# Mixer projections as three fp32r passes, with split weights formed on ScalarE and VectorE

## The edit

The mixer's products also become three fp32r passes. `hT` becomes `hTh` and `hTl`, and the mixed rows become `mixAh`/`mixAl` and `mixTh`/`mixTl`: the high part is written by ScalarE, the rest by VectorE. A layer's weights are divided into 28 units, four to a piece, of 1024 columns a partition (560 in B). For each unit ScalarE writes the high part and VectorE the rest into one of four slots (`mixw`, three of them in the ring's space above 48 KB, and `mixw3`). TensorE waits for both in each unit, and a slot is written again when TensorE is done with it. GpSimd forms no rest. A ring slot of the mixer now has 16 KB a partition and is free when the last rest of its piece is formed. To make room the arena's tiles share space, and the experts' activations share that of `hTh` and `hTl`. The diff is cut to its core.

```diff
-ARENA = 22300
+ARENA = 20300
...
+M_K, M_Q, M_B, M_X, M_G, M_A, M_L, MIX_UNITS = 0, 4, 8, 12, 16, 20, 24, 28
+MSLOTS = 4
+MIX_AT = 4096
...
+        mixw = ring_scope.enter_context(nc.sbuf_tensor("mixw", [P, MSLOTS - 1, 2, D], F32R))
+        ring_scope.close()
         ring = sb("ring", [P, SLOTS, SLOT])
+        mixw3 = sb("mixw3", [P, 2, D], F32R)
         xs = sb("xs", [P, NT, D])
-        xn = sb("xn", [P, NT, D])
-        hT = sb("hT", [P, KD, SEQ])
+        hTh = sb("hTh", [P, KD, SEQ], F32R)
...
+        mixAh = mixed_scope.enter_context(nc.sbuf_tensor("mixAh", [P, HPG, SEQ], F32R))
+        mixAl = mixed_scope.enter_context(nc.sbuf_tensor("mixAl", [P, HPG, SEQ], F32R))
...
+        def piece_range(p):
+
+            i = p % (MIX_PIECES + FFN_PIECES)
+            if i < MIX_PIECES:
+                return (i + 1) % SLOTS * MIX_AT, MIX_AT
+            return (0, 2, 1)[(i - MIX_PIECES) % SLOTS] * SLOT, SLOT
+
         def piece_at(p):
-            return ring[:, p % SLOTS, :]
+            a, n = piece_range(p)
+            return ring.rearrange("p s n -> p (s n)")[:, a:a + n]
+
+        def mix_high(n):
+            return mixw3[:, 0, :] if n % MSLOTS == MSLOTS - 1 else mixw[:, n % MSLOTS, 0, :]
+
+        def mix_rest(n):
+            return mixw3[:, 1, :] if n % MSLOTS == MSLOTS - 1 else mixw[:, n % MSLOTS, 1, :]
+
+        def mix_shape(w, n):
+
+            if n < M_B:
+                return w.rearrange("p (k n) -> p k n", k=2)
+            if n < M_X:
+                return w[:, 0:2 * W_KW].rearrange("p (k n) -> p k n", k=2)
+            return w.rearrange("p (k n) -> p k n", k=KD) if n < M_A else w
+
+        def mix_piece(n):
+            return (0, 1, 2, 4, 5, 6, 7)[n // 4]
+
+        def mix_source(l, n):
+
+            p = l * (MIX_PIECES + FFN_PIECES) + mix_piece(n)
+            i = n % 4
+            if n < M_X:
+                return ring3(p, KD, W_KW if n >= M_B else 512)[:, 2 * i:2 * i + 2, :]
+            return ring3(p, KD, 512)[:, :, i * P:(i + 1) * P] if n < M_A else ring3(p, 4, D)[:, i, :]
+
+        def rest_name(l, n):
+
+            return "mwl_ready", MIX_UNITS * l + n + 1
+
+        def high_unit(eng, l, n):
+
+            if n % 4 == 0:
+                wait_piece(eng, l * (MIX_PIECES + FFN_PIECES) + mix_piece(n))
+            used = MIX_UNITS * l + n - MSLOTS + 1
+            if n >= MSLOTS:
+                eng.wait_ge(S["munit_used"], used)
+            eng.activation(mix_shape(mix_high(n), n), mix_source(l, n), ACT.Copy).then_inc(S["mwh_ready"], 1)
+
+        def rest_unit(eng, l, n):
+
+            eng.wait_ge(S["mwh_ready"], MIX_UNITS * l + n + 1)
+            eng.tensor_tensor(mix_shape(mix_rest(n), n), mix_source(l, n), mix_shape(mix_high(n), n).bitcast(F32), ALU.subtract)\
+               .then_inc(S[rest_name(l, n)[0]], 1)
...
-                    return [("ks_done", l + 1), ("q_done", 2 * l + 2), ("kw_done", 2 * l + 2), ("cmph_done", l + 1),
-                            ("lrux_done", 2 * l + 2), ("lrug_done", 2 * l + 2), ("outa_done", 4 * l + 4), ("outl_done", 4 * l + 4)][i]
+                    if i == 3:
+                        return [("cmph_done", l + 1)]
+                    n = 4 * (0, 1, 2, 0, 3, 4, 5, 6)[i] + 3
+                    return [rest_name(l, n)] if i != 4 else [rest_name(l, n - 1), rest_name(l, n)]
...
+            def room(p):
+
+                a, n = piece_range(p)
+                names = dict()
+                for q in range(max(p - 5, 0), p):
+                    b, m = piece_range(q)
+                    if q == p - SLOTS or (a < b + m and b < a + n):
+                        names.update(freed(q))
+                if a + n > SLOTS * MIX_AT and p < MIX_PIECES + SLOTS:
+                    names["munit_used"] = MIX_UNITS
+                for name, count in names.items():
+                    sp.wait_ge(S[name], count)
 
...
+                for n in range(3):
+                    high_unit(act, l, n)
                 norm_turned(2 * l, R_G1 + 8 * l)
-
-                act.wait_ge(S["kc_done"], L)
-                act.activation(kcraw, bank[0][:, :].rearrange("p (t d) -> p t d", t=NT), ACT.Copy).then_inc(S["kc_raw"], 1)
-                act.wait_ge(S["ks_done"], L)
-                ks = bank[2][:, :].rearrange("p (t d) -> p t d", t=NT)
+                for n in range(3, 7):
+                    high_unit(act, l, n)
+                act.wait_ge(S["munit_used"], MIX_UNITS * l + M_Q)
+                act.activation(kcraw, bank[4][:, :].rearrange("p (t d) -> p t d", t=NT), ACT.Copy).then_inc(S["kc_raw"], 1)
+                high_unit(act, l, 7)
+                ks = bank[5][:, :].rearrange("p (t d) -> p t d", t=NT)
                 act.activation(sqk[:, :, 0, :], ks[:, :, 0:P], ACT.Square).then_inc(S["k_sq"], 1)
                 act.activation(vv[:, :, 0, :], ks[:, :, P:2 * P], ACT.Copy).then_inc(S["v_ready"], 1)
+                for n in range(8, 11):
+                    high_unit(act, l, n)
+                act.wait_ge(S["munit_used"], MIX_UNITS * l + M_B)
...
+                    if i in (0, 1, 5, 6):
+                        high_unit(act, l, M_A + (0, 1, 0, 0, 0, 2, 3)[i])
...
+                high_unit(act, l, M_L)
+                high_unit(act, l, M_L + 1)
                 act.wait_ge(S["ysq_ready"], L)
                 for m in range(NC_LRU):
-                    act.activation(mixT[:, m, :], xc[:, m, :], ACT.Copy,
+                    act.activation(mixTh[:, m, :], xc[:, m, :], ACT.Copy,
                                    scale=par[:, R_OG + 8 * l + m:R_OG + 8 * l + m + 1]).then_inc(S["ymix_ready"], 1)
+                high_unit(act, l, M_L + 2)
+                high_unit(act, l, M_L + 3)
                 act.wait_ge(S["lsum_done"], L)
...
+                if n != 1:
+                    rest_unit(dve, n // 2, 0)
+                for k in range(KD):
+                    dve.wait_ge(S["hT_high"], KD * n + 2 * (k // 2 + 1))
+                    dve.scalar_tensor_tensor(hTl[:, k, :], bank[4 * (n % 2) + k // 2][:, (k % 2) * SEQ:(k % 2 + 1) * SEQ],
+                                             par[:, row + k:row + k + 1], hTh[:, k, :].bitcast(F32),
+                                             ALU.mult, ALU.subtract).then_inc(S["hT_rest"], 1)
+                    if n != 1 and k == 3:
+                        rest_unit(dve, n // 2, 1)
...
+                for n in range(2, 7):
+                    rest_unit(dve, l, n)
...
+                def att_out_rest(p):
+
+                    t = ROWS[p]
+                    dve.wait_ge(S["osq_done"], 2 * l + p + 1)
+                    for hh in range(HPG):
+                        g = R_OA + HPG * l + hh
+                        dve.scalar_tensor_tensor(mixAl[:, hh, t * P:(t + 1) * P], bank[4 + p][:, hh * P:(hh + 1) * P],
+                                                 par[:, g:g + 1], mixAh[:, hh, t * P:(t + 1) * P].bitcast(F32),
+                                                 ALU.mult, ALU.subtract).then_inc(S["att_rest"], 1)
...
+                rest_unit(dve, l, M_X + 3)
...
+                rest_unit(dve, l, M_G)
...
+                    if i < 3:
+                        rest_unit(dve, l, M_G + 1 + i)
...
+                    if i == 4:
+                        att_out_rest(0)
+                    if i in (2, 3, 5, 6):
+                        rest_unit(dve, l, M_A + (0, 0, 0, 1, 0, 2, 3)[i])
                     if i == 7:
                         inverse(1, 2, 3)
-                        x_add(0, 0, 0)
+                att_out_rest(1)
+                x_add(0, 0, 0)
                 dve.wait_ge(S["mult_ready"], L)
                 for m in range(NC_LRU):
                     dve.tensor_tensor_scan(tt[:, m, :], aa[:, m, :], ii[:, m, :], 0.0, ALU.mult, ALU.add)\
                        .then_inc(S["scan_ready"], 1)
                 x_add(0, 0, 1)
                 inverse(2, 3, 4)
+                rest_unit(dve, l, M_L)
+                rest_unit(dve, l, M_L + 1)
+                for m in range(NC_LRU):
+                    dve.wait_ge(S["ymix_ready"], 4 * l + m + 1)
+                    dve.scalar_tensor_tensor(mixTl[:, m, :], xc[:, m, :], par[:, R_OG + 8 * l + m:R_OG + 8 * l + m + 1],
+                                             mixTh[:, m, :].bitcast(F32), ALU.mult, ALU.subtract).then_inc(S["ymix_rest"], 1)
+                rest_unit(dve, l, M_L + 2)
+                rest_unit(dve, l, M_L + 3)
                 for c in range(2):
                     x_add(0, 1, c)
                 inverse(3, 0, 2)
...
+                def high_ready(n):
+
+                    pe.wait_ge(S["mwh_ready"], MIX_UNITS * l + n + 1)
+
+                def rest_ready(n):
+
+                    name, count = rest_name(l, n)
+                    pe.wait_ge(S[name], count)
+
+                def project(n, outs):
+
+                    high, rest = mix_shape(mix_high(n), n), mix_shape(mix_rest(n), n)
+                    high_ready(n)
+                    for i in range(2):
+                        k = 2 * (n % 4) + i
```

(112 more changed lines are left out.)

184 lines of the change are left out of this document (90 added, 94 removed).

## The computation

```python
for l in range(DEPTH):
    h = rms_norm(x, norm1_g[l])
    proj = h @ w_in[l]                       # 1024 x 2328
    (lru_x, lru_gate, q, kc, vc, ksl, vsl, kwn, vwn, gts) = jnp.split(proj, split_at, axis=-1)
    y_lru = lru_group(lru_x, lru_gate, ...)  # conv, gates, scan, gelu
    y_att = nsa_group(q, kc, vc, ksl, vsl, kwn, vwn, ...)
    mix = jnp.concatenate([rms_norm(y_lru, out_norm_g[l, :D_LRU]),
                           rms_norm(y_att, out_norm_g[l, D_LRU:])], axis=-1)
    x = x + mix @ w_out[l]                   # 1024 x 1024
    h = rms_norm(x, norm2_g[l])
    f = swiglu(h, ...) if l % 2 == 0 else moe_swiglu(h, ...)
    x = x + f
```

## The kernel as it stood

| | |
|---|---|
| median of three runs | 1290.17 us (1288.27 to 1290.18) |
| profiled execution | 1289.8 us, span 1288.0 us |
| TensorE (PE) busy | 1237.3 us, 96% |
| VectorE (DVE) busy | 938.8 us, 73% |
| ScalarE (ACT) busy | 847.9 us, 66% |
| GpSimd (POOL) busy | 139.8 us, 11% |
| mean granted TensorE clock | 0.985 |

### One profiled run, no edit

How to read it: one execution, slowest core, us unless ns; L and a number is a source line. 1 busy time by engine, 2 the same in 40 slices (tenths; PEclk the granted TensorE clock), 3 DMA queues, 4 the chain that set the end, 5 groups by cost and what they waited for, 6 DMA issues and landing times.

```text
span 1288.0 us, 18996 instructions
## 1 busy us (share of the span) xinstructions
PE 1237.3 (96%) x6560; PEld 1021.6 (79%) x6560; DVE 938.8 (73%) x1302; ACT 847.9 (66%) x1164; POOL 139.8 (11%) x124
## 2 busy tenths in 40 slices
PE   5999989999979999999999999999999999999996
PEld 4687489999966765888888888888888888888885
DVE  1266355555422855799999999998998998998995
ACT  3247254444421474778887887987887887888884
POOL 2004400000000063010110110200200200201000
PEclk9999979999989999999999999999999999999998
DMA  7551525555317316699999999999999999999993
GB/s 250 182 146 34 174 96 195 196 197 196 132 36 233 94 67 245 233 356 388 370 383 376 377 385 367 381 384 372 380 386 364 386 384 367 374 397 362 367 389 88
DMA packets 120174, 357.12 MB, mean 277 GB/s; under 512 B 5377, under 2 KB 30137, under 8 KB 120132
## 3 DMA queue, kind: packets, MB, share of 16 engines
q1 hardware_dynamic: 115168, 346.24, 72.8%
q0 software_dynamic: 2928, 10.03, 2.9%
q10 hardware_dynamic: 2036, 0.29, 0.1%
HBM read 350.23 MB, written 6.30 MB: 277 GB/s over the span
## 4 chain that ended last, share of the span: by engine, by line
issue 56%; PE 31%; POOL 5%; DVE 3%; ACT 3%; ACTq 1%; POOLq 0%; DVEq 0%
PE bank L1432 6%; PE bank L1702 5%; PE bank L1590 4%; PE bank L1688 3%; PE bank L1438 3%; PE bank L1692 3%; PE bank L1689 3%; POOL stamp L585 2%; POOL out_dram L610 1%; PE bank L1486 1%; POOL xrow L592 1%; DVE arena L1084 0%; ACT arena L757 0%; DVE wl L1194 0%; ACT arena L723 0%
## 5 line engine op out<-in xcount | busy, mean ns | idle before, releaser
L1194 DVE TENSOR_TENSOR wl<-ring,wh 128x1024 fp32r<-128x1024 f32 (+2 forms) x576 | 636.5, 1138 | 60.5 <-ACT wh L892 40.4
L892 ACT ACTIVATE wh<-ring 128x1024 fp32r<-128x1024 f32 (+2 forms) x576 | 559.5, 988 | 128.7 <-PE bank L1787 125.1
L1782 PE MATMUL bank<-wh,xgh 128*128 128x512 f32 (+1 forms) x768 | 227.2, 377 | 1.4 <-DVE xgl L1338 1.4
L1787 PE MATMUL bank<-wl,xgh 128*128 128x512 f32 (+1 forms) x768 | 225.0, 374 | 0.0
L1784 PE MATMUL bank<-wh,xgl 128*128 128x512 f32 (+1 forms) x768 | 223.9, 373 | 0.0
L1787 PEld LDWEIGHTS bank<-wl,xgh 128*128 128x128 f32 x768 | 135.3, 188 | 25.9
L1784 PEld LDWEIGHTS bank<-wh,xgl 128*128 128x128 f32 x768 | 134.9, 188 | 26.3
L1782 PEld LDWEIGHTS bank<-wh,xgh 128*128 128x128 f32 x768 | 134.3, 188 | 25.6 <-DVE xgl L1338 1.6
L1223 DVE TENSOR_TENSOR wl<-ring,wh 128x1024 fp32r<-128x1024 f32 x66 | 80.2, 1225 | 69.6 <-ACT wh L838 69.6
L838 ACT ACTIVATE wh<-ring 128x1024 fp32r<-128x1024 f32 x66 | 69.3, 1059 | 76.7 <-PE bank L1692 57.1
L1782 PE MATMUL bank<-wh,ehidTh 128*128 128x512 f32 x352 | 113.2, 395 | 0.0
(11 more groups left out here) (314 smaller groups left out, 1383.1 us busy)
## 6 DMA issues: line engine op xcount, KB each, us to landing
ring<-in_moe_w_gate_dram SPq DMA_DIRECT2D x32, 2048.0 KB, 8.6
ring<-in_moe_w_up_dram SPq DMA_DIRECT2D x32, 2048.0 KB, 8.9
ring<-in_moe_w_down_dram SPq DMA_DIRECT2D x32, 2048.0 KB, 9.3
ring<-in_moe_w_gate_dram SPq DMA_DIRECT2D x16, 1536.0 KB, 7.5
ring<-in_moe_w_up_dram SPq DMA_DIRECT2D x16, 1536.0 KB, 9.2
ring<-in_moe_w_down_dram SPq DMA_DIRECT2D x8, 3072.0 KB, 12.6
ring<-in_w_in_dram SPq DMA_DIRECT2D x8, 2048.0 KB, 7.9
ring<-in_ffn_w_gate_dram SPq DMA_DIRECT2D x11, 1024.0 KB, 5.5
```

Of the source, the lines that this page charges most:

```text
L892: act.activation(unit_in(wh, u), unit_source(u), ACT.Copy).then_inc(S["wh_ready"], 1)
L1194: dve.tensor_tensor(unit_in(wl, u), unit_source(u), unit_in(wh, u).bitcast(F32), ALU.subtract)\
L1782: mm(b[:, 0:hi - lo], high, h[:, lo:hi], start=first, stop=False, skip_group_check=True)
L1787: last = mm(b[:, 0:hi - lo], high, rest[:, lo:hi], start=False, stop=last_one, skip_group_check=True)
```

## Timing with the edit

Slower: a run takes 1.6% more time than it did.

The changed kernel took 1309.93 us in the median (1306.96 to 1312.57, four runs) against 1289.22 us, a ratio of 1.016 with a 95% interval of 1.0129 to 1.0192.

The account below looks back on a forecast made before the run. Both mixers were taken as held by TensorE, with VectorE and ScalarE carrying the loop's chain part of the time; 9 - 5 + 4 gave 8 us a layer, 16 in all: 1290 - 16 = 1274 us, range 1257 to 1291.

Parts of the forecast that it names:

- The saving on TensorE: A layer's mixer product columns: 95.5 us before and about 75.4 us after, 20 us less.
- Ahead of the loop: About 9 us of product time saved a layer, with mostly idle ScalarE and VectorE hiding the high parts and rests.
- I estimate a loop 5 us longer rather than shorter: Attention loop of each layer: added rests on VectorE make it 5 us longer despite cheaper products.
- 12 us of rests: Attention loop: about nine weight rests and the attention rests add some 12 us on VectorE.
- 12 us of free time: Attention loop: VectorE has 12 us free in 48, between waits.
- The sum: Whole kernel: 9 - 5 + 4, or 8 us a layer, 16 us in all, giving 1274 us.
- Behind the loop: Products save 5 to 6 us, scans come later, the recurrent output waits; about 4 us a layer are kept.
- near 1.2 us: Price of each of the 28 weight rests that a layer adds on VectorE.
- The expert stage stays as it is: The experts, more than half of the span, were to keep their time unchanged.
- strongest way to a slower kernel: Loop and behind: VectorE's queue order stalls TensorE, some 15 us a layer longer, clock 0.74, about 1300 us; slower 0.14.

## Afterwards

### Why the prediction was wrong

**The main cause.** The change was forecast at 1274 us (1257 to 1291) and took 1309.93. That is 20.7 us slower than the kernel before. What the change saved on TensorE was more than lost on VectorE, in the attention loop and behind it, in two ways that add up. First, the rests of the attention output stand in VectorE's queue ahead of a softmax step and of the scans, and wait there for ScalarE (5.43 and 3.55 us idle in layer 0): with those rests placed later and the same work, the kernel took 1295.05 us, 14.9 us less. Second, 13 weight rests a layer of 1.2 us or more each, six of them on the chain in layer 0's loop with 1.14 us or more: formed over 16 columns instead of 1024, the kernel took 1294.62 us, 15.3 us less. With both the kernel took 1281.47 us, 28.5 us less and 0.7% faster than the kernel before. A third and smaller loss, about 7 us, is in the experts and comes from the tiles' new places in memory.

**The saving on TensorE: right as a mechanism, partly reached.** Ahead of the loop 9 us a layer were forecast. Layer 1 got 7.1 us (54.2 to 47.1 us from the first projection to the first score). Layer 0 got 0.7, which is less than this point varies: in other executions with the same projections the first score came between 78.1 and 81.5 us. Its first projection starts 2.6 us later, behind three high parts on ScalarE (2.95 us of the chain), and the chain then holds a load of 7.67 us, as the next weights go to a slot that is free only when VectorE has formed the last rest of its old ones. These two were read from the trace and not tried alone. That the columns count there is shown by a fourth pass added to each product: 1329.11 us, 19.2 us more, with 9.2 us more ahead of layer 0's first score and 12.1 ahead of layer 1's.

**The step that failed: the loop.** "I estimate a loop 5 us longer rather than shorter" came from adding 12 us of rests to 12 us of free time. The loop grew by 11.6 us in layer 0 (50.5 to 62.1) and by 9.0 in layer 1 (50.4 to 59.4). The free time was not there to be filled: it was VectorE waiting inside a round trip over three engines, and a rest ahead of a score or a softmax step lengthens that round by its whole 1.14 us. The sum also took only the length of the attention rests (1.12 us for four), not the wait in front of them that the queue's order makes. Placing the ones in the loop a step later gave about 8 us over both layers: the difference between both moves (14.9 us) and the scans' move alone (6.7).

**Behind the loop.** Here 4 us a layer were to be kept. From the last value product to the first dense product layer 0 took 40.0 us, 38.2 before; from the last value product to the experts' first transpose layer 1 took 83.5 us, 77.2 before. The prediction said that the scans would come later, but not that they would stand behind a wait for ScalarE: they started at 146.6 us although their input was ready at 139.9. With only the scans moved ahead of those rests the kernel took 1303.26 us, 6.7 us less. The price of "near 1.2 us" for a rest was also low here: the last rest of the attention part and the first two of the recurrent part took 2.19, 2.88 and 2.91 us in layer 0. In the chain behind the scans stands GpSimd and not these rests, and what they cost was not tried alone.

**"The expert stage stays as it is."** It did not: 704.4 us from the first to the last transpose became 711.4, one expert 94.36 to 95.34, with the same instructions. The kernel before the change with nothing but the experts' activations moved in memory took 1301.84 us, 95.57 an expert. With the attention rests later and one small tile 48 bytes longer, which shifts all tiles behind it, the kernel took 1288.34 us and 94.36 an expert; without the 48 bytes 1295.05 and 95.34. This term was put at nothing in the sum. The 48 bytes gave 6.7 us, about a third of the loss of 20.7.

**The dense part** and its surroundings became 5.5 us shorter (201.3 to 195.8), which the sum had not either; its steady products of 256 columns go from 120 to about 117 ns from start to start. With the attention rests later it was 194.8 us, and with the 48 bytes as well 198.9 us, at 120 ns from start to start again, so that most of this comes from the tiles' places.

**The clock.** The prediction's strongest way to a slower kernel, about 1300 us, had VectorE's program order make TensorE wait in the loop and behind it while the clock stays low. The clock did fall, but as a companion: 87 us at 1.2 GHz instead of 39. The fourth pass brought this down to 53 us, and the kernel became slower by 19.2 us; moving the rests lifted the mean from 0.967 to 0.978 without more columns. What the clock costs is in the stretches that begin after a wait: TensorE stood idle for 2.99 us up to 155.9 us, the granted clock was 0.5 from 155 to 165 us, and the first recurrent output products start 0.43 us apart at 159.5 us and 0.23 us apart from 165.6 us on. That way to a slower kernel had the right seat of the loss, VectorE's program order; it was given as the exception, and it was the rule. The Trainium skill, page "TensorE: Matmul & The Clock Gate", section "What's actually happening", has 1.2 GHz as the level of an idle array and 2.4 GHz as that of a busy one; the fall to 0.5 at the end of the wait of 2.99 us agrees.

### What to carry to other kernels

Idle time of an engine inside a loop that goes round several engines is not room: ask for each added instruction what stands behind it in the queue, and whether its own input is ready when its turn comes. When work is moved to another engine, price both its volume and its place in the queue; here they cost 15 us each. And when a change moves tiles, compare a stage whose instructions did not change: if its products take another time, shift the tiles before judging the change.

### What the runs showed of the hardware that was not expected

- The time of a TensorE pass depends on where its operands lie in memory. Passes of 512 columns of fp32r, back to back at 2.4 GHz, take 226.7 ns in one layout and 233.3 in another; those of 256 columns 120 and about 117. For an expert of 94.36 us the slower layout costs about 1 us. The Trainium skill, page "TensorE: Matmul & The Clock Gate", section "Wait — 56ns, not 53.3ns?", gives 215.7 ns from start to start for back-to-back matmuls of 512 columns at the full clock; the passes here, each with its own weight load, did not come down to it in any of these steady stretches, and the measurement decides.
- In the changed kernel, the experts' activations 3572 bytes further on in the same tiles gave 95.54 us an expert (95.34 without); with the attention rests later, a shift of 48 bytes for all tiles behind a small one took it from 95.34 to 94.36. No rule came out of five layouts.
- A rest on VectorE took longer in places where GpSimd was multiplying two tiles at the same time. In layer 0 of the changed kernel two rests from 151.2 us on took 2.88 and 2.91 us, and one at 138.8 us 2.19, where most take 1.22; formed over 16 columns, the one that then began at 132.1 us still took 1.12 us instead of 0.17. Other rests of about 1.2 us overlapped with GpSimd and were not longer (one at 45.45 us), so this is what the traces show and not a rule.
